# The attention of a first mixer as one pipeline of 24 heads in place of three of eight

### Which function is being tuned?

```python
def hybrid_mixer(h, w_in, pos_k, w1_k, w2_k, pos_v, w1_v, w2_v, w_out, rel_bias):
    proj = h @ w_in
    qa, ka, va, qb, kcb, vcb, ksb, vsb, kwb, vwb, gb = jnp.split(proj, PROJ_SPLITS, axis=-1)
    out_a = moba_attention(heads(qa, 8), heads(ka, 8), heads(va, 8), rel_bias[:, :8].T)
    gates = jax.nn.sigmoid(gb)
    out_b = nsa_attention(heads(qb, 8), ..., gates, rel_bias[:, 8:].T, ...)
    o = jnp.concatenate([merge(out_a), merge(out_b)], axis=-1)
    return o @ w_out
# in nsa_attention, for each token: blocks of 32 keys and values, every 16 tokens
    k_cmp = silu((blocks(kc) + pos_k) @ w1_k) @ w2_k        # and v_cmp alike
    out = gate0 * softmax(q k_cmp) v_cmp + gate1 * softmax(q k_sel) v_sel + gate2 * softmax(q k_win) v_win
```

### Which lines change?

The 24 heads become one pipeline of 26 steps (selected, window, moba), with the scores in bank 2 and the turned probabilities in bank 3 throughout. The weight units are in another order: the query and key columns of moba heads 0 to 3 first, then the four compression units, the moba values, and the columns of heads 4 to 7. Behind each of the steps 0 to 17 stands half a unit; behind 18 to 20 the compressed branch; behind 22 the turn of the nsa sums; behind 23 and 24 the first token half of two output units, whose second halves stand after the last step. `cols_half_tensor` is one half of `cols_tensor`. The window sums are added to the nsa output before the compressed ones and no longer after them, and the hidden layer of the compression is copied by VectorE and passed through Silu by ScalarE afterwards.

```diff
-    mixer1 = [True] * 6 + [True, False] * 4 + [True] * 6
+    mixer1 = [True] * 8 + [False] * 4 + [True] * 8
...
+MIXER_SUMS = ((6, 7), (6, 7), (4, 5))
+MIXER_LAST = (23, 7, 15)
...
-    k.selected = Attention(k, "selected", heads(1), LR, PR, PT, [2], [3], (6, 7))
-    k.window = Attention(k, "window", heads(2), LR, PR, PT, [2], [3], (4, 5))
-    k.moba = Attention(k, "moba", heads(0), LR, PR, PT, [4], [5], (6, 7))
+    k.mixer = Attention(k, "mixer", heads(1) + heads(2) + heads(0), LR, PR, PT, [2], [3], None)
...
+def compress_vector(k, dve, s):
+    dve.wait_ge(*k.s_used.after(U_MIX + 9 + 2 * s))
+    dve.e.tensor_copy(k.HT[0:30, s, :], k.P[s][0:30, 0:256]).then_inc(*k.s_ev.inc("ht", s))
...
+def moba_values_tensor(k, pe, n, i):
+    u = U_MIX + 12 + n
+    wh, wl = weights(k, u)
+    pe.wait_ge(*k.s_lo.after(u))
+    for j in (2 * i, 2 * i + 1):
+        c, w = n * 4 + j, slice(j * 512, (j + 1) * 512)
+        for a in range(2):
+            last = mm3(pe, k.P[a][:, :], k.xt[:, c, a, 0, :], k.xt[:, c, a, 1, :], wh[:, w], wl[:, w], c == 0, c == 7)
+    if i:
+        last.then_inc(*k.s_used.inc(u))
+
+def mixer_between_tensor(k, pe, i):
+    U = U_MIX
+    if i < 2:
+        cols_half_tensor(k, pe, U + 5, 7, i)
+    elif i < 6:
+        n = (i - 2) // 2
+        pe.wait_ge(*k.s_ea.after("gate", n))
+        cols_half_tensor(k, pe, U + 6 + n, n, i % 2)
+    elif i < 10:
+        s = (i - 6) // 2
+        pe.wait_ge(*k.s_ea.after("qk", s))
+        compress_tensor(k, pe, s, i % 2)
+    elif i < 14:
+        for s in range(2):
+            pe.wait_ge(*k.s_ev.after("ht", s))
+        moba_values_tensor(k, pe, (i - 10) // 2, i % 2)
+        if i == 12:
+            for s in range(2):
+                compressed_tensor(k, pe, s)
+        if i == 13:
+            cmp_tensor(k, pe, 0)
+    elif i < 18:
+        n = (i - 14) // 2
+        pe.wait_ge(*k.s_ea.after("va", n))
+        cols_half_tensor(k, pe, U + 14 + n, n, i % 2)
+        if i == 15:
+            cmp_tensor(k, pe, 1)
+    elif i < 21:
+        cmp_tensor(k, pe, i - 15)
+    elif i == 22:
+        turn_tensor(k, pe, "nsa", tiles(k.O), lambda a, g: [k.s_ev.after("o", "c", a)], ((0, 1), (1, 1)), (4, 5))
+    elif i in (23, 24):
+        pe.wait_ge(*k.s_xl.after("nsa", 0, 1))
+        out_tensor(k, pe, U + i - 7, i - 21, i == 23, 0)
...
 def mixer_tensor(k, pe, lead):
...
+    def scores_need(i):
+        if i < 8:
+            return [k.s_dup[0].after(), k.s_dup[1].after(), k.s_po.after("dup", 0), k.s_ea.after("bias", 7)] + (
+                [k.s_ev.after("qb", 1)] if i >= 4 else [])
+        if i < 16:
+            return [k.s_dup[2].after(), k.s_dup[3].after(), k.s_po.after("dup", 1)]
+        return [k.s_ea.after("qk", n) for n in ((0, 1) if i < 20 else (2, 3))]
+
+    def sums_need(i):
+        if i < 16:
+            return [k.s_ev.after("vg", 1), k.s_ev.after("qb", 1)]
+        return [k.s_ea.after("va", 0), k.s_ea.after("va", 1), k.s_ev.after("cl", 1)]
...
+    for i in range(26):
+        att.tensor(pe, i, scores_need(i), sums_need(i - 2))
+        mixer_between_tensor(k, pe, i)
+    pe.wait_ge(*k.s_xl.after("nsa", 1, 1))
+    out_tensor(k, pe, U + 16, 2, True, 1).then_inc(*k.s_used.inc(U + 16))
     turn_tensor(k, pe, "moba", tiles(k.O), lambda a, g: [k.s_ev.after("o", 0, a)], ((0, 0), (1, 0)), (4, 5))
+    out_tensor(k, pe, U + 17, 3, False, 1).then_inc(*k.s_used.inc(U + 17))
     for a in range(2):
         pe.wait_ge(*k.s_xl.after("moba", a, 0))
     out_last_tensor(k, pe, "mx", ((U + 18, 0), (U + 19, 1)), lead)
...
 def mixer_scalar(k, act):
...
+    for i in range(26):
+        k.mixer.scalar(act, i)
+        if i == 0:
+            hi_to(k, act, U + 7)
+        if i == 4:
+            head_cols_out(U + 6, 0, k.QA[:, 0:2, :], 0.125, 0)
+        if i == 6:
+            head_cols_out(U + 7, 1, k.KA[:, 0:2, :], 1.0, 1)
+        if i == 9:
+            hi_to(k, act, U + 12)
+        if i == 10:
+            compress_scalar(k, act)
+        if i in (11, 12):
+            hi_to(k, act, U + i + 2)
+        if i == 14:
+            for a in range(2):
+                act.wait_ge(*k.s_used.after(U + 13))
+                act.e.activation(k.VA[:, a, :], P[a][:, :], ACT.Copy).then_inc(*k.s_ea.inc("va", a))
+            hi_to(k, act, U + 15)
+        if i == 16:
+            head_cols_out(U + 14, 0, k.QA[:, 2:4, :], 0.125, 2)
+            hi_to(k, act, U + 16)
+        if i == 17:
+            cmp_scalar(k, act, 2)
+        if i == 18:
+            head_cols_out(U + 15, 1, k.KA[:, 2:4, :], 1.0, 3)
+            hi_to(k, act, U + 17)
+        if i in (19, 20):
+            cmp_scalar(k, act, i - 16)
+        if i == 20:
+            hi_to(k, act, U + 18)
+        if i == 23:
+            turn_scalar(k, act, "nsa", U + 15, ((0, 1), (1, 1)), (4, 5))
+            hi_to(k, act, U + 19)
...
 def mixer_vector(k, dve):
...
+    for i in range(26):
+        k.mixer.vector(dve, i)
+        if i == 0:
+            lo_to(k, dve, U + 7)
+        if i == 2:
+            dve.wait_ge(*k.s_used.after(U + 5))
+            dve.e.tensor_scalar(k.QB[:, 2:4, :], to_tiles(k, 7), 0.125, None, ALU.mult).then_inc(*k.s_ev.inc("qb", 1))
+        if i in (3, 4):
+            blocks_vector(k, dve, i - 3)
+        if i == 8:
+            compress_vector(k, dve, 0)
+        if i == 9:
+            lo_to(k, dve, U + 12)
+        if i == 10:
+            compress_vector(k, dve, 1)
+            normalise_vector(k, dve, 1)
+        if i in (11, 12):
+            lo_to(k, dve, U + i + 2)
+        if i == 13:
+            for s in range(2):
+                compressed_vector(k, dve, s)
+        if i == 14:
+            cmp_vector(k, dve, 0)
+            lo_to(k, dve, U + 15)
+        if i == 16:
+            cmp_vector(k, dve, 1)
+            lo_to(k, dve, U + 16)
+        if i == 18:
+            normalise_vector(k, dve, 2)
+            cmp_vector(k, dve, 2)
+        if i in (19, 20):
+            lo_to(k, dve, U + i - 2)
+        if i == 21:
+            cmp_vector(k, dve, 5)
+        if i == 23:
+            turn_vector(k, dve, "nsa", ((0, 1), (1, 1)), (4, 5))
+    normalise_vector(k, dve, 0)
     turn_vector(k, dve, "moba", ((0, 0), (1, 0)), (4, 5))
     lo_to(k, dve, U + 20)
...
-    for n in range(4):
-        tiles(w, [(0, 256, 512, 768)[n], (128, 384, 640, 896)[n]])
-        units.append(w1[n])
+    tiles(w, [0, 128, 512, 640])
+    units += w1
     for k in (0, 4):
         units.append(by_rows(w, slice(1024, 1536), k, k + 4))
+    tiles(w, [256, 384, 768, 896])
```

More of the change, by code:

```diff
@@ L808, in sums_tensor @@
             for j, (o, s) in enumerate(parts[a]):
-                last = mm(pe, k.P[self.OB[a]][:, c:c + 64], self.Pt[r][:, o:o + 128], h["v"](s), j == 0,
+                last = mm(pe, k.P[h.get("sums", self.OB)[a]][:, c:c + 64], self.Pt[r][:, o:o + 128], h["v"](s), j == 0,
                           j == len(parts[a]) - 1)
@@ L933, in heads @@
                          v=lambda s, g=g: k.VG[:, s, (which - 1) * 128 + g * 64:(which - 1) * 128 + g * 64 + 64])
-            us.append(dict(u, col=h * 64, slot=8 * which + h))
+            us.append(dict(u, col=h * 64, slot=8 * which + h, sums=MIXER_SUMS[which]))
         return us
-    k.selected = Attention(k, "selected", heads(1), LR, PR, PT, [2], [3], (6, 7))
-    k.window = Attention(k, "window", heads(2), LR, PR, PT, [2], [3], (4, 5))
-    k.moba = Attention(k, "moba", heads(0), LR, PR, PT, [4], [5], (6, 7))
+    k.mixer = Attention(k, "mixer", heads(1) + heads(2) + heads(0), LR, PR, PT, [2], [3], None)
 def bias_tensor(k, pe, j):
@@ L993, in compress_tensor @@
 def compress_tensor(k, pe, s, half):
-    b, u = 4 + s, U_MIX + 7 + 2 * (2 * s + half)
+    b, u = s, U_MIX + 8 + 2 * s + half
     w = k.raw[u % NRAW]
@@ L1002, in compress_tensor, with compress_scalar @@
     last.then_inc(*k.s_used.inc(u))
[L1005 to L1008, removed]
+def compress_vector(k, dve, s):
+    dve.wait_ge(*k.s_used.after(U_MIX + 9 + 2 * s))
+    dve.e.tensor_copy(k.HT[0:30, s, :], k.P[s][0:30, 0:256]).then_inc(*k.s_ev.inc("ht", s))
+def compress_scalar(k, act):
+    for s in range(2):
+        act.wait_ge(*k.s_ev.after("ht", s))
+        act.e.activation(k.HT[0:30, s, :], k.HT[0:30, s, :], ACT.Silu).then_inc(*k.s_ea.inc("ht", s))
 def compressed_tensor(k, pe, s):
-    b = 4 + s
+    b = 6 + s
+    pe.wait_ge(*k.s_ev.after("o", 1, s))
     pe.wait_ge(*k.s_ea.after("ht", s))
@@ L1021, in compressed_vector @@
     dve.wait_ge(*k.s_pe.after("ht", s))
-    dve.e.tensor_copy(k.HD[:, s, :, :], k.P[4 + s][:, 0:60].rearrange("p (m n) -> p m n", m=2)).then_inc(*k.s_ev.inc("hd", s))
+    dve.e.tensor_copy(k.HD[:, s, :, :], k.P[6 + s][:, 0:60].rearrange("p (m n) -> p m n", m=2)).then_inc(*k.s_ev.inc("hd", s))
 def cmp_tensor(k, pe, step):
@@ L1029, in cmp_tensor @@
     if step == 0:
-        for a in range(2):
-            pe.wait_ge(*k.s_ev.after("o", 1, a))
         for s in range(2):
@@ L1052, in cmp_tensor @@
         for q in (2 * step - 6, 2 * step - 5):
-            b = 7 - q % 2
```

(98 more changed lines are left out.)

### Where does the old version spend its time?

The page is one execution under the profiler, slowest core; times in us unless marked ns, Lnnn a source line. Parts: engine busy times, 40 slices in busy tenths (PEclk is TensorE's granted clock), DMA queues, the critical chain, the costliest instruction groups (busy, mean ns, idle before and its releaser), DMA issues. The chain is left out here.

```text
span 1668.6 us, 29819 instructions
## 1 busy us (share of the span) xinstructions
PE 1628.1 (98%) x13094; PEld 1493.8 (90%) x13094; DVE 944.2 (57%) x1199; ACT 789.7 (47%) x1047; POOL 130.0 (8%) x117
## 2 busy tenths in 40 slices
PE   7999999988999999999999999999999999999998
PEld 6999997767999999999998889999999998889997
DVE  6544463445645565455895675455745465574545
ACT  6444444434534454444665244444534355564443
POOL 0000020000000001000276201000020001001000
PEclk9999999869999999999999999999999999999999
DMA  7755553312655545555530146555554543445542
GB/s 279 276 177 181 178 177 152 127 49 77 241 193 183 180 167 213 178 196 180 181 127 4 29 176 232 178 197 178 202 202 177 190 146 140 139 177 203 195 177 76
DMA packets 40865, 280.67 MB, mean 168 GB/s; under 512 B 4794, under 2 KB 4794, under 8 KB 8864
## 3 DMA queue, kind: packets, MB, share of 16 engines
q1 hardware_dynamic: 39024, 272.40, 45.6%
q0 software_dynamic: 1712, 6.37, 1.1%
HBM read 277.14 MB, written 1.08 MB: 167 GB/s over the span
## 5 line engine op out<-in xcount | busy, mean ns | idle before, releaser
L231 PE MATMUL P<-xt,whi 128*128 128x256 f32 x5088 | 928.9, 284 | 3.9 <-ACT whi L205 2.6
L231 PEld LDWEIGHTS P<-xt,whi 128*128 128x128 f32 x5088 | 798.9, 192 | 18.2 <-issue 8.6
L231 PE MATMUL P<-xt,wlo 128*128 128x256 f32 x2544 | 701.6, 283 | 0.0
L219 DVE TENSOR_TENSOR wlo<-raw,whi 128x2048 fp32r<-128x2048 f32 x245 | 560.0, 2291 | 79.4 <-PE P L231 75.5
L205 ACT ACTIVATE whi<-raw 128x2048 fp32r<-128x2048 f32 x245 | 467.3, 1908 | 153.1 <-PE P L231 119.2
L231 PEld LDWEIGHTS P<-xt,wlo 128*128 128x128 f32 x2544 | 487.9, 192 | 0.0
L687 DVE TENSOR_TENSOR AR<-P,AR 128x256 f32<-128x256 f32 x114 | 48.4, 425 | 333.1 <-ACT AR L658 333.1
L658 ACT ACTIVATE AR<-P 128x256 f32<-128x256 f32 x114 | 43.8, 384 | 353.0 <-PE P L231 353.0
L231 PE MATMUL P<-whi,hh 128*128 128x512 f32 x504 | 197.9, 393 | 0.0
L231 PE MATMUL P<-wlo,hh 128*128 128x512 f32 x504 | 196.8, 390 | 0.0
L231 PE MATMUL P<-whi,hl 128*128 128x512 f32 x504 | 196.1, 389 | 0.0
(11 more groups left out here) (225 smaller groups left out, 922.5 us busy)
## 6 DMA issues: line engine op xcount, KB each, us to landing
raw<-ws SPq DMA_DIRECT2D x249, 1024.0 KB, 4.8
gb<-gains SPq DMA_DIRECT2D x14, 512.0 KB, 7.3
AR<-by_distance POOLq DMA_DIRECT2D x1, 3072.0 KB, 19.2
x<-x_in SPq DMA_DIRECT2D x2, 512.0 KB, 4.1
AR<-mem_in POOLq DMA_DIRECT2D x1, 1024.0 KB, 5.2
AR<-gains SPq DMA_DIRECT2D x2, 512.0 KB, 4.9
out<-x SPq DMA_DIRECT2D x2, 512.0 KB, 2.6
cs<-cst SPq DMA_DIRECT2D x1, 737.0 KB, 14.6
```

The costliest lines, as they stand in the source:

```text
L219: dve.e.tensor_tensor(k.wlo[n % NLO][:, :], k.raw[u % NRAW][:, :], k.whi[n % NHI][:, :].bitcast(F32), ALU.subtract).then_inc(*k.s_lo.inc(u))
L231: return pe.e.matmul(o, l, r, start=start, stop=stop, skip_group_check=True)
```

### How long did it take before?

| | before |
|---|---|
| time, median of 3 runs | 1672.84 us (1670.93 to 1675.1) |
| the profiled execution's own time | 1669.91 us |
| its span in the profile | 1668.6 us |
| TensorE busy | 1628.1 us (98%) |
| VectorE busy | 944.2 us (57%) |
| ScalarE busy | 789.7 us (47%) |
| mean granted TensorE clock | 0.986 |

### What did the forecast say?

TensorE bounds the first mixer where unit work covers attention steps, otherwise one head's VectorE-ScalarE chain. Terms of 97, 36 and 7 us, given as 141 against 151.7, less 3 to 4 for half clock, gave 1665.5 us (1655 to 1675, 8 in 10).

### Faster or slower?

The edit hardly moved the run time (-0.17%).

| | before | changed |
|---|---|---|
| time, median of 20 runs | 1673.6 us (1670.21 to 1676.9) | 1670.8 us (1668.28 to 1672.68) |
| ratio to before, 95% interval | | 0.9983 (0.9975 to 0.9990) |
| the profiled execution's own time | 1669.91 us | 1672.64 us |
| its span in the profile | 1668.6 us | 1671.3 us |

The changed kernel is faster by 0.17%, 2.8 us, which is less than half of what was forecast. So the traces show where the stretch changed, and not the 2.8 us by themselves.

A forecast was written before the change was run, and what follows sets the result against it.

The forecast's parts named there:

- The three terms of the sum: Rebuilt stretch: 97 us for steps 0 to 17, 36 for steps 18 to 25, 7 for two output halves and turn.
- the sum of 97 us for steps 0 to 17: Steps 0 to 17, with five column and two value units spread by halves, were to take 97 us, stalls included.
- stalls of 1 to 2 us: At steps 2, 10 and 14 TensorE was to wait 1 to 2 us each for an eviction behind the head's work.
- splits between heads as the way to a slower kernel: Splits of 2.3 us on VectorE delay every step; stretch about 160 us, 1681 us in all; slower by over 0.3%: 0.14.
- the price of 3 to 4 us for a half clock in part of steps 18 to 23: Steps 18 to 23 were to run partly at the half clock, at a cost of 3 to 4 us.
- Steps 18 to 25: Compressed branch, its gated sums and the nsa turn, with little behind them: 36 us, before 3 to 4 for half clock.
- the cover of the last drain: Output units cover the last pipeline's drain; two output halves and the turn were to take 7 us.
- The steady step of 4.8 to 5.9 us: An attention step with half a unit behind it was estimated at 4.8 to 5.9 us.
- The base: The stretch before the change, end of gate rows to second turn of the moba sums: 151.7 us.

### Why was the prediction right in direction and wrong in size?

The forecast was 7 us, from 151.7 us for the stretch between the gate rows and the second turn of the moba sums down to 144.5; the traced changed kernel needed 152.9 and, in a second trace, 151.2, and the time fell by 2.8 us. The main cause of the small gain is that idle time and half clock were moved and not removed: the two drains in the middle went away, but TensorE idled 12.1 and 10.9 us in the traced stretch to the first residual, where it had idled 11.9, and the mean clock was 0.87 where it had been 0.86. With the two new holes mended, one by moving a split and one by products that nobody reads, the kernel took 1663.3 us, 6.9 us less by the ratios and beyond the forecast of 1665.5. That the direction came out right is in part luck, as the stretch whose shrinking was to give the gain did not shrink clear of its noise in the traces. The three terms of the sum (97, 36 and 7 us) also make 140 us and not the 141 that it was built on.

- The step that failed first was the sum of 97 us for steps 0 to 17, with stalls of 1 to 2 us. It took 103.2 us (237.23 to 340.43), 101.4 in the second trace, and most of the difference is in front of head 3. At step 0 VectorE makes a low part ahead of head 1, and that waits 2.92 us for the high part, which stands on ScalarE behind head 0's exponential. So head 1's maximum began at 246.14 us, TensorE idled 3.14 of 10 us, and the clock fell to 0.66 from 250 to 260 us, where the sum had no half clock. With that split two steps later alone the kernel took 1667.5 us, 2.3 us less by the ratios, and these steps took 98.4 us. The prediction had named splits between heads as the way to a slower kernel, for all steps; it came true for one. The three stalls that the sum did count, at steps 2, 10 and 14, were waits of 1.34, 0.66 and 1.34 us. The steps 6 to 9 hold one compression unit each, used raw, and not half a unit as the description of the change has it.
- The second was the price of 3 to 4 us for a half clock in part of steps 18 to 23. Steps 18 to 25, forecast with it at about 40 us, took 44.6 (340.43 to 385.00). TensorE waits 1.34 us for the keys' eviction at step 18 and 2.93 us at step 19, because the copies that the compressed branch waits for stand on ScalarE behind head 19's exponential; then it runs 30 us at half clock, and the compressed sums with the next head's scores take 8.66 us. With products in these waits alone the kernel took 1667.0 us, 3.5 us less, and these steps 41.2 us (340.41 to 381.60).
- What holds the clock down after these waits stays open. With every wait of steps 18 to 20 filled, TensorE busy without a gap from 340 to 360 us, the clock was still 0.62 from 350 to 360 us and the kernel no faster; with the 16 small products of the compressed sums replaced by two wide ones, but a wait of 1.06 us left ahead of them, it fell all the same. So neither the wait nor the 16 products are needed for the fall; whether each is enough for it stays open, as no run left out both at once. The steps 20 to 22 have only attention and the compressed branch, no weight unit. In the traces the clock came back for good when the output units did, from step 23 on, though in some it was up for a short while before (0.64 from 360 to 370 us in the second trace of the changed kernel). Whether it is the small products or their weight loads was not told apart.
- The step that held was the cover of the last drain: output halves of 7 us with the turn. The traced tail took 5.1 us to the second turn (385.00 to 390.11), less than that. With these two halves put behind the turn, the kernel took 1676.4 us, 5.2 us more than the changed kernel, so this part alone is worth more than the whole gain. The steady step of 4.8 to 5.9 us held as well: 4.86 us behind half a column unit (257.93 to 262.79), 5.51 behind one compression unit (272.53 to 278.04).
- The base was read from a profiled execution at a mean clock of 0.986. Of 58 timed runs of the kernel before, on four chips, 37 were at 0.980 to 0.984 and took 1671.7 us and more. The changed kernel has no such runs, and at an equal clock it is no faster: 1670.5 us against 1670.9 at 0.985, and 1672.0 against 1668.3 at 0.986, each from 3 to 18 runs. The measured 2.8 us may thus be lost clock that the changed kernel escapes, which the prediction had not counted; no trace shows it in place, so this much of the account is argued and not shown.

The two levels are those that the Trainium skill gives in TensorE: Matmul & The Clock Gate, section Part 1: The HAM clock gate: 1.2 and 2.4 GHz, set by how busy TensorE has lately been; the rows agree, with 0.50 and 1.00. The Trainium skill, in the section HAM oscillation — how this bites in real kernels of the same page, warns of idle gaps between matmuls. The run that filled the waits agrees with that, though the longest of them, 2.93 us, is shorter than the gaps that the section names, and the measurement decides. The run whose clock fell to 0.62 without any gap in the profile shows that a gap is not needed.

### What carries over to other kernels?

When pipelines are joined to spare their drains, walk the first steps and the last ones engine by engine: an instruction queued between two heads on a helper engine delays all that follows, and one late head leaves a hole that costs the clock as well. Keep some dense weight work for every step to the end of the pipeline, the steps with the small products above all; that is advice from where the clock stayed up here, and no run spread weight units over steps 18 to 22. Read the granted clock of the timed runs too before taking one trace as the base of a sum.

### What did the runs show of the hardware that was not expected?

- Useless work can pay: 38 products that nobody reads, put into waits of which the longest ended at the same moment (348.74 us) as before, made the kernel 3.5 us faster by the ratios, and the turns behind that wait took 1.08 us in place of 1.56, as the clock was kept.
- A TensorE that the profile shows as busy can lose its clock: 1.00 from 340 to 350 us and 0.62 from 350 to 360 us, without idle time in either window.
- A product of 128x128 by 256 columns took 0.31 us between products with other weights, and 0.12 us in a row with its like (22 from 345.62 to 348.50, their ends overlapping). The Trainium skill states in TensorE: Matmul & The Clock Gate, section LDWEIGHTS (loading the stationary operand), that a weight load costs by its columns and not by its rows; the trace agrees, since between these products the loads of 15 rows took 0.18 us each and those of 128 rows 0.19, all of 128 columns.
- The same program ran at mean clocks of 0.980 to 0.986, with 8 us between the medians at the two ends (1676.5 us from 2 runs and 1668.3 us from 3).
